# Constants made on the chip, buffers moved, and the last six stream items issued in gated pieces, in a decoder-block kernel on eight cores

### What is the reference?

```python
ada = silu(c) @ w_ada + b_ada           # shift1, scale1, gate1, shift2, scale2, gate2
u = rms_norm(x, norm1_g) * (1 + scale1) + shift1
aq, ak, av, mq, mk, mv, mo, mi, mf, gates = split(u @ w_in)
# branch A: three groups of dilated sliding-window attention, QK norm, relative bias,
#           groups merged by their softmax denominators
y_att = att @ w_att_out
# branch B: causal convolution of width 4 on mq, mk; mLSTM with input and forget gates mi, mf
h = rms_norm(mlstm(silu(conv(mq)), silu(conv(mk)), mv, mi, log_sigmoid(mf))) * sigmoid(mo)
y_ml = h @ w_ml_out
x = x + gate1 * ((sigmoid(gA) * y_att + sigmoid(gB) * y_ml) @ w_out)
u2 = rms_norm(x, norm2_g) * (1 + scale2) + shift2
x = x + gate2 * (square(relu(u2 @ w_ff1)) @ w_ff2)
```

### Which lines change?

Six things change together.

- `ident`, `stacked` and `flip` leave the constant input; GpSimd makes them in `cst` from `ones`.
- `ifhi`, `iflo` shrink from 128 to 40 columns per row and move to the place of `frow`; they are zeroed after `frow` has been stored.
- `yatt`, `ysum` and `hdn` move from 160.125 KB on to 152.125 KB on, so that the place at 160.125, where mkT lies first, isn't given back; the place at 104 comes free with `g_done` 8 and not 12; the late place at 152.125 goes.
- The product of the gate columns (`ifhi`, `iflo`) on TensorE comes after k0 and not before it, and its followers on VectorE and ScalarE are put later.
- The transposes of the gate rows (`e_turned`) come after qa.
- The last six items are issued in pieces: five in halves, the last in quarters, and each piece waits for the landing of the third piece ahead of it (the very first piece, for that of the item two ahead).

```diff
-HALVED = 3
+END_PIECES = 4
+HALVES = 5
+FIRST_HALF = NS - 1 - HALVES
...
-        (80, -1, "free", nth("gb", 0)), (191.125, -1, "early", nth("qb", 0)), (160.125, nth("v0", 0) - 0.2, "mscores", nth("gb", 3)),
+        (80, -1, "free", nth("gb", 0)), (191.125, -1, "early", nth("qb", 0)), (160.125, nth("v0", 0) - 0.2, "mscores", NP + 2),
...
-        (96, nth("mv0", 0), "g2", NP + 2), (104, nth("mv0", 0), "g2", NP + 2), (112, nth("mv0", 0), "g2", NP + 2),
-        (144.125, nth("mv0", 0), "nq", NP + 2), (152.125, nth("mv0", 0), "nq", NP + 2),
+        (96, nth("mv0", 0), "g2", NP + 2), (104, nth("gb", 1) + 0.5, "g1", NP + 2), (112, nth("mv0", 0), "g2", NP + 2),
+        (144.125, nth("mv0", 0), "nq", NP + 2),
...
-    yatt = at("yatt", 160.125, [P, DC, OWN])
-    ysum = at("ysum", 162.125, [P, DC, OWN])
-    hdn = at("hdn", 164.125, [P, 2, DC, OWN])
+    yatt = at("yatt", 152.125, [P, DC, OWN])
+    ysum = at("ysum", 154.125, [P, DC, OWN])
+    hdn = at("hdn", 156.125, [P, 2, DC, OWN])
...
-            sp.dma_start(cst[:], cst_in).then_inc(cst_landed, 16)
+            sp.dma_start(cst[:, Z_COLS:], cst_in).then_inc(cst_landed, 16)
...
-                if n < NS - HALVED:
+                if n < FIRST_HALF:
                     sp.dma_start(wraw[q][:], stream[n]).then_inc(landed[q], 16)
+                elif n < NS - 1:
+                    m, width = n - FIRST_HALF, PE_ELEMS // 2
+                    if m == 0:
+                        item_landed(sp, n - 2)
+                    elif m == 1:
+                        item_landed(sp, n - 2)
+                    else:
+                        second_landed(sp, n - 2)
+                    sp.dma_start(wraw[q][:, 0:width], stream[n, :, 0:width]).then_inc(landed[q], 16)
+                    if m >= 1:
+                        item_landed(sp, n - 1)
+                    sp.dma_start(wraw[q][:, width:], stream[n, :, width:]).then_inc(part_landed[m], 16)
                 else:
-                    cut = PE_ELEMS // 4 * (3 if n == NS - 1 else 2)
-                    sp.dma_start(wraw[q][:, 0:cut], stream[n, :, 0:cut]).then_inc(landed[q], 16)
-                    sp.dma_start(wraw[q][:, cut:], stream[n, :, cut:]).then_inc(rest_landed[n - NS + HALVED], 16)
+                    width = PE_ELEMS // END_PIECES
+                    for i in range(END_PIECES):
+                        if i == 0:
+                            second_landed(sp, n - 2)
+                        elif i == 1:
+                            item_landed(sp, n - 1)
+                        elif i == 3:
+                            second_landed(sp, n - 1)
+                        piece = slice(i * width, (i + 1) * width)
+                        sp.dma_start(wraw[q][:, piece], stream[n, :, piece]).then_inc(
+                            rest_landed[i - 1] if i else landed[q], 16)
...
+            pool.wait_ge(consts_set, 1)
+            diagonal(ident, 0, -1).then_inc(pool_made, 1)
+            diagonal(flip[:, 0:OWN], 1 - OWN, 1)
+            diagonal(flip[:, OWN:], 1 - P, 1)
+            pool.wait_ge(pool_made, 1)
+            G.tensor_tensor(stacked, ident[:, 0:OWN], ident[:, OWN:], ALU.add)
```

More of the change, by code:

```diff
@@ L275, in block_kernel @@
     k1sq = at("k1sq", 187.125, [P, AH, DH])
-    ifhi = at("ifhi", 160.125, [P, DC, P], F32R)
-    iflo = at("iflo", 164.125, [P, DC, P], F32R)
+    ifhi = at("ifhi", 183.125, [P, DC, 32 + MLH], F32R)
+    iflo = at("iflo", 184.375, [P, DC, 32 + MLH], F32R)
     mkT = at("mkT", 160.125, [P, MLH // 2, SEQ])
-    yatt = at("yatt", 160.125, [P, DC, OWN])
-    ysum = at("ysum", 162.125, [P, DC, OWN])
-    hdn = at("hdn", 164.125, [P, 2, DC, OWN])
+    yatt = at("yatt", 152.125, [P, DC, OWN])
+    ysum = at("ysum", 154.125, [P, DC, OWN])
+    hdn = at("hdn", 156.125, [P, 2, DC, OWN])
     ybuf = at("ybuf", 168.125, [P, 2, PN])
@@ L391, in block_kernel @@
         cst_landed = sem("cst_landed")
-        x_landed = [sem(f"x{i}_landed") for i in range(DC // 2)]
+        part_landed = [sem(f"part{i}_landed") for i in range(HALVES)]
         oh_landed = sem("oh_landed")
@@ L395, in block_kernel @@
         landed = [sem(f"place{k}_landed") for k in range(len(wraw))]
-        rest_landed = [sem(f"rest{i}_landed") for i in range(HALVED)]
+        rest_landed = [sem(f"end_piece{i}_landed") for i in range(1, END_PIECES)]
         frow_stored = sem("frow_stored")
@@ L412, in block_kernel @@
         ada_columns = sem("ada_columns")
-        xown_copied = sem("xown_copied")
+        pool_made = sem("pool_made")
         x_squared = sem("x_squared")
@@ L541, in item_landed, with second_landed @@
             eng.wait_ge(landed[PLACE[n]], 16 * (TURN_OF_PLACE[n] + 1))
+        def second_landed(eng, n):
+            m = n - FIRST_HALF
+            eng.wait_ge(part_landed[m], 32 if m < DC // 2 else 16)
         def taken_up(eng, n):
@@ L572, in _ @@
         def _(sp):
-            sp.dma_start(cst[:], cst_in).then_inc(cst_landed, 16)
+            sp.dma_start(cst[:, Z_COLS:], cst_in).then_inc(cst_landed, 16)
             for d in range(0, DC, 2):
-                sp.dma_start(xT[:, d:d + 2, :], xT_in[:, d:d + 2, :]).then_inc(x_landed[d // 2], 16)
+                sp.dma_start(xT[:, d:d + 2, :], xT_in[:, d:d + 2, :]).then_inc(part_landed[d // 2], 16)
             for n in range(NS):
@@ L603, in _ @@
                         block_done(sp, "v0")
+                    elif event == "g1":
+                        sp.wait_ge(g_done, 8)
                     elif event == "g2":
@@ L634, in _, with diagonal @@
             G = nc.gpsimd
-            for part in x_landed:
+            def diagonal(at, base, slope):
+                return G.affine_select(out=at, in_=ones[:, 0:at.shape[1]], compare_op=ALU.is_equal, fill=0.0, base=base,
+                                       pattern=[[slope, at.shape[1]]], channel_multiplier=1)
+            pool.wait_ge(consts_set, 1)
[4 more added lines that the diff above has]
+            G.tensor_tensor(stacked, ident[:, 0:OWN], ident[:, OWN:], ALU.add)
+            for part in part_landed[:DC // 2]:
                 pool.wait_ge(part, 16)
-            G.tensor_copy(xown[:], xT[:].rearrange("p d (i r) -> p d i r", r=8)[:, :, :, 7]).then_inc(xown_copied, 1)
+            G.tensor_copy(xown[:], xT[:].rearrange("p d (i r) -> p d i r", r=8)[:, :, :, 7]).then_inc(pool_made, 1)
             pool.wait_ge(if_hi, 1)
@@ L682, in _ @@
             for e in range(DC // 2):
-                act.wait_ge(x_landed[e], 16)
+                act.wait_ge(part_landed[e], 16)
                 if e >= 2:
@@ L693, in _ @@
             act.dma_start(f_dram.ap(), frow[:]).then_inc(frow_stored, 16)
[L694 to L697, removed]
             act.wait_ge(consts_set, 1)
@@ L718, in _ @@
                 high("k0", d)
+            act.wait_ge(if_landed, 16)
+            act.wait_ge(if_zeroed, 1)
+            A.copy(ifhi[:, :, 0:MLH], if_raw[:, :, 0:MLH])
+            A.copy(ifhi[:, :, 32:32 + MLH], if_raw[:, :, MLH:]).then_inc(if_hi, 1)
             for c in range(4):
                 act.wait_ge(conv_summed, c + 1)
-                if c == 0:
-                    act.wait_ge(if_product, 1)
                 A.activation(mkT[:, c, :], cacc[:, c, :], ACT.Sigmoid).then_inc(conv_sigmoid, 1)
@@ L728, in _ @@
                 high("k1", d)
-            act.wait_ge(lf_abs, 1)
-            link(A.activation(rows[32:40, 1, :], rows[32:40, 1, :], ACT.Exp, scale=-1.0))
-            A.activation(rows[32:40, 1, :], rows[32:40, 1, :], ACT.Ln, bias=1.0).then_inc(lf_log, 1)
             for d in range(PK):
@@ L760, in _ @@
             A.copy(late_row, ps[:, 6, :]).then_inc(ada_copied, 1)
+            act.wait_ge(lf_abs, 1)
+            link(A.activation(rows[32:40, 1, :], rows[32:40, 1, :], ACT.Exp, scale=-1.0))
+            A.activation(rows[32:40, 1, :], rows[32:40, 1, :], ACT.Ln, bias=1.0).then_inc(lf_log, 1)
             for d in range(PK, DC):
@@ L766, in _ @@
                 high("v1", d)
-            act.wait_ge(e_columns, 1)
-            A.activation(em4, em4, ACT.Exp).then_inc(em_exp, 1)
             block_done(act, "k1")
@@ L785, in _ @@
             square_heads(0, "qa")
+            act.wait_ge(e_columns, 1)
+            A.activation(em4, em4, ACT.Exp).then_inc(em_exp, 1)
             rstd_heads(0)
@@ L906, in _ @@
             V.memset(qbd[:], 0.0)
-            V.memset(ifhi[:].bitcast(F32), 0.0)
-            V.memset(iflo[:].bitcast(F32), 0.0).then_inc(if_zeroed, 1)
             V.memset(eps, EPS).then_inc(consts_set, 1)
@@ L1009, in _ @@
                 low("mq", d)
-            dve.wait_ge(xown_copied, 1)
+            dve.wait_ge(pool_made, 2)
             V.memset(cpad[:, :, 0:TAPS - 1], 0.0).then_inc(cpad_zeroed, 1)
+            dve.wait_ge(frow_stored, 16)
+            V.memset(ifhi[:].bitcast(F32), 0.0)
+            V.memset(iflo[:].bitcast(F32), 0.0).then_inc(if_zeroed, 1)
             for d in range(PK):
@@ L1032, in _ @@
                             ALU.add).then_inc(mq_summed, 1)
+            for d in range(PK):
```

(49 more changed lines are left out.)

### What does the profiler show before the change?

One profiled execution on the slowest core, in us unless ns is written; L12 is line 12 of the kernel. 1 busy time (PEld: TensorE's weight loads), 2 busy tenths in 40 slices (PEclk: granted clock), 3 DMA queues, 4 the chain that ended last, 5 costly groups with the idle time before them and its releaser, 6 DMA issues.

```text
span 346.1 us, 4617 instructions; the slowest of 8 cores (344.2 to 346.1 us)
## 1 busy us (share of the span) xinstructions
PE 313.7 (91%) x1899; PEld 185.0 (53%) x1899; DVE 154.2 (45%) x273; ACT 91.2 (26%) x176; POOL 12.1 (4%) x13
## 2 busy tenths in 40 slices
PE   4869999999999999989999899999997999766675
PEld 0437778776668933574359679793346333211212
DVE  4346555874988663469547821124125110100102
ACT  2552323324266642452330511110402010000000
POOL 0100000200000030005000000000000000000000
PEclk9989999999999999999999999999999999999999
DMA  7999999999999999999999999999999999999991
GB/s 195 314 332 351 338 332 344 286 363 323 330 347 348 340 345 343 344 347 329 337 307 335 360 338 341 346 339 351 338 327 326 340 348 340 347 342 340 332 286 71
DMA packets 17225, 112.81 MB, mean 326 GB/s; under 512 B 2183, under 2 KB 2823, under 8 KB 4276
## 3 DMA queue, kind: packets, MB, share of 16 engines
q1 hardware_dynamic: 16992, 112.20, 96.2%
q10 hardware_dynamic: 212, 0.32, 0.3%
HBM read 112.18 MB, written 0.33 MB: 325 GB/s over the span
## 4 chain that ended last, share of the span: by engine, by line
PE 76%; DMA 18%; ACT 2%; DVE 2%; issue 1%; ACTq 0%; DVEq 0%
PE ps L1393 19%; DMA wraw<-in_stream 17%; PE ps L1343 11%; PE ps L1344 9%; PE ps L1345 9%; PE ps L1445 3%; PE ps L1305 3%; PE ps L1329 2%; PE ps L1581 2%; PE ps L1468 1%; PE ps L1456 1%; DMA oh<-in_oh 1%; PE ps L1653 1%; PE ps L1475 1%; PE ps L1539 1%
## 5 line engine op out<-in xcount | busy, mean ns | idle before, releaser
L980 DVE COPY ybuf<-ps 128x512 f32<-128x512 f32 x13 | 9.0, 692 | 71.1 <-PE ps L1393 69.6
L1343 PE MATMUL ps<-uhi,wparts 128*128 128x512 f32 (+1 forms) x96 | 36.3, 378 | 3.0 <-DVE ulo L951 3.0
L1393 PE MATMUL ps<-wraw,ust 128*64 128x512 f32 x160 | 37.0, 596 | 0.0
L1393 PE MATMUL ps<-wraw,hdn 128*64 128x512 f32 x112 | 26.6, 601 | 9.0 <-DMA wraw<-in_stream 8.9
L1344 PE MATMUL ps<-ulo,wparts 128*128 128x512 f32 (+1 forms) x96 | 34.2, 357 | 0.0
L1345 PE MATMUL ps<-uhi,wparts 128*128 128x512 f32 (+1 forms) x96 | 34.2, 356 | 0.0
L1393 PE MATMUL ps<-wraw,u 128*64 128x512 f32 x128 | 29.0, 596 | 4.6 <-DMA wraw<-in_stream 4.4
L902 DVE TENSOR_TENSOR wparts<-wraw,wparts 128x512 fp32r<-128x512 f32 x40 | 28.1, 732 | 6.4 <-ACT wparts L675 6.3
L675 ACT CAST wparts<-wraw 128x512 fp32r<-128x512 f32 x40 | 23.1, 617 | 22.6 <-DMA wraw<-in_stream 13.0
L1343 PEld LDWEIGHTS ps<-uhi,wparts 128*128 128x128 f32 x96 | 18.1, 189 | 14.4 <-issue 11.3
L1393 PEld LDWEIGHTS ps<-wraw,ust 128*64 128x64 f32 x160 | 11.5, 136 | 19.9 <-issue 19.9
(11 more groups left out here) (291 smaller groups left out, 495.3 us busy)
## 6 DMA issues: line engine op xcount, KB each, us to landing
wraw<-in_stream SPq DMA_DIRECT2D x101, 1024.0 KB, 23.6
xT<-in_xT SPq DMA_DIRECT2D x4, 512.0 KB, 8.1
wraw<-in_stream SPq DMA_DIRECT2D x4, 512.0 KB, 30.6
wraw<-in_stream SPq DMA_DIRECT2D x1, 768.0 KB, 24.5
stage<-toeplitz_rows SPq DMA_DIRECT2D x4, 96.0 KB, 23.0
wraw<-in_stream SPq DMA_DIRECT2D x1, 256.0 KB, 22.3
out_own<-obuf SPq DMA_DIRECT2D x2, 128.0 KB, 1.7
cst<-in_cst SPq DMA_DIRECT2D x1, 230.0 KB, 4.2
```

The lines of the kernel that those rows point to most:

```text
L980: V.tensor_copy(ybuf[:, e % 2, :], ps[:, BANKS[b], :]).then_inc(y_copied, 1)
L1343: T.matmul(o, ah, bh, start=start, stop=False)
L1393: last = T.matmul(ps[side * OWN:(side + 1) * OWN, BANKS[b], :], st[:, row if k0 is None else k0 + k, :], wraw[q][:, c0:c0 + PN], start=row ...
```

### How long did it take before?

| what | value |
|---|---|
| time, median of 3 runs | 350.08 us (348.94 to 350.35) |
| the profiled execution's own time | 347.81 us |
| its span on the slowest core | 346.1 us (cores: 344.2 to 346.1) |
| PE busy | 313.7 us, 91% |
| DVE, ACT, POOL busy | 154.2, 91.2, 12.1 us |
| bytes moved by DMA | 112.81 MB, mean 326 GB/s |
| chain that ended last | PE 76%, DMA 18% |

### What happened to the run time?

New time over old: 1.0146, so slower.

| what | before | after |
|---|---|---|
| time, median of 4 runs each | 349.70 us | 354.61 us (353.90 to 355.23) |
| ratio, 95% interval | | 1.0146 (1.0122 to 1.0171) |
| profiled execution, span of the slowest core | 346.1 us | 352.2 us (cores: 349.0 to 352.2) |
| PE busy | 313.7 us | 328.6 us |
| bytes moved by DMA | 112.81 MB | 112.65 MB |

The change made the kernel slower by 1.46%, 4.9 us. Here and in the experiments a time is the median of all executions and a ratio is over the fast ones alone; without the slow executions, in which the cores of one die take longer at a lower granted clock, no median moves by more than 1.4 us and no conclusion turns, though in the second series the kernel before and the one with the old tail then rest on one execution each.

What follows compares the result with a forecast made beforehand. The prediction took the weight stream over DMA to bound the kernel: 350.1 us less 0.5 us for fewer constant bytes at the front and 1.5 us for a more even tail gave 348.1 us, range 345.8 to 350.8 us.

Steps and rivals of the forecast that it cites:

- The stream of weights is the bound: Whole kernel: DMA engines at 9 tenths or more in slices 2 to 37, so only bytes and full-rate time count.
- 164 KB less at the front, 0.5 us: Front: three matrices made on GpSimd save 164 KB of constants, 0.5 us at 334 GB/s, moving everything behind up.
- An engine that is ahead waits and the late ones run faster meanwhile: Tail: gates hold back engines ahead; a busy engine moves 25.8 GB/s with 57% active, against 21.3 with all.
- Half of the 3.1 us of the uneven end is won: Tail, 334 to 340.9 us: 1.03 MB too little moved, 3.1 us; gates win half, 1.5 us.
- the way to the other side: First gate: engines some 7 us apart, over half run dry; loses 3 us instead of winning 1.5, giving 352 us.
- Issuing fits, since an issue takes 0.57 us against 1.5 us of transfer: Tail: issuing 512 KB into an empty queue takes 0.57 us against 1.5 us of transfer, so issuing fits.
- Reordering, later gate product and moved buffers are worth nothing: VectorE and TensorE work and buffer places: behind a queue that never runs empty, so given nothing.

Runs made afterwards that it cites:

- second series: Follow-up runs on another chip: whole change, tail put back, new tail alone on the kernel before, first gate alone; the kernel before took 356.79 us.
- old tail: Changed kernel with its tail put back, last three items cut in two and issued without waits: 350.91 us in the first series, 352.98 us in the second series.
- first series: Follow-up runs on one chip: tail put back, pieces without gates, gates eight pieces deep; the kernel before took 355.86 us, the whole change was not run.

### Why was the prediction wrong?

The outcome: 354.61 us against 349.70 us, 1.46% slower; predicted were 348.1 us, a range of 345.8 to 350.8 us and a chance of 0.14 for slower. **The main cause is the waits in the tail: the last six items of the weight stream (1 MB each), issued piece by piece, each piece waiting for the landing of the third piece ahead, with about 1.5 MB in flight.** In the two traces both kernels moved 334 GB/s up to 312 us, and the whole distance of 5.7 us between the last landings arises behind that: 4.6 us in a stretch of 10.7 us before the first gated piece gets going (190 GB/s against 336), 1.1 us after it. In a second series of runs the kernel with only the tail put back took 352.98 us and the whole change beside it 356.36 us; the new tail alone on the kernel before took 359.09 us against 356.79 us. On cores 0 to 3 there, whose clock was 1.00 from 60 to 128 us as in the two traces, these differences are 4.4 and 5.0 us. With the same pieces and only the first wait kept, the time was 353.88 us.

- *The stream of weights is the bound.* Right in the two traces: the DMA share is 0.99 up to 312 us in both kernels. It didn't hold in the later series, see the last point.
- *164 KB less at the front, 0.5 us.* The bytes fell by 0.16 MB (112.81 to 112.65). The first item of the stream is issued at 3.17 us against 3.56 us, 0.4 us earlier; that this reaches the end isn't seen alone in any run.
- *An engine that is ahead waits and the late ones run faster meanwhile.* The mechanism is there: after the change, 74 GB/s at a share of 0.18 is 26 GB/s for each busy engine, against 21.3 with all active (other cores' engines stood too at that time). But faster by a fifth is little when 13 of 16 stand.
- *Half of the 3.1 us of the uneven end is won.* **This is the step that failed.** Nothing was won: the stretch behind the first gate ran at 255 GB/s, below even the 267 GB/s of the old, uneven end. Two things had been judged wrongly. First, the engines were 7 us apart at the end (in the trace before they run out from 334 to 341 us), which is 2.4 MB at 340 GB/s; a gate that asks for the landing of a piece asks for the slowest engine, and with 1 MB in flight behind it most others are dry by then. In the trace after they run out from 312 to 322 us, and one engine of 16 is busy when the gate opens. That was named as the way to the other side and taken as unlikely; it is what happened, but its loss of 3 us (352.6 us by the prediction's own terms, not 352) was too small as well. Second, the waits behind the first gate held the rate down, as the next point says.
- *Issuing fits, since an issue takes 0.57 us against 1.5 us of transfer.* The issue is even shorter, 0.33 us. But it isn't the time that counts. From issue to landing 512 KB took 6.0 us, and three pieces in flight (1.57 million bytes) in 6.0 us are 262 GB/s; measured were 255. The two numbers are tied: the 6.0 us hold the time behind the pieces ahead, and with 4 MB in flight a piece took 13.7 us. So it is an estimate from these figures that 340 GB/s wanted 2 MB in flight, or 4.4 MB with the distance of the engines; depths between 1.5 and 4 MB were not run. In the first series of runs the kernel took 351.97 us with waits eight pieces deep (4 MB), 350.91 us with the old tail and 352.10 us with the same pieces and no waits.
- *Reordering, later gate product and moved buffers are worth nothing.* Right in the two traces (334 GB/s up to 312 us in both). In the two later series, in which the kernel before was 6 to 7 us slower, all but the tail gained 3.8 to 4.9 us, 1.0% to 1.4% (352.98 against 356.79 us, 350.91 against 355.86 us), and in one of them the whole change came out even with the kernel before (356.36 and 356.79 us). So the 1.46% belong to the conditions in which the stream never starved. That the waits cost is common to both, 3.4 us in the series in which the whole change and the old tail were run.

The Trainium skill's page "DMA: Bandwidth & Descriptors", section "Why a DMA increments its semaphore by 16 and not by 1", says that the engines of one transfer finish independently and the semaphore counts them; the first gate agrees, as it opens when the share is 0.06, one engine of 16. The same page, under "Anatomy of one DMA — SWDGE (gpsimd) path", gives about 2 us of fixed cost for a transfer, for another issue path than this kernel's. An estimate from that page, 2 us beside 1.5 us of transfer, makes 3.5 us for a piece alone; three pieces in flight at 340 GB/s leave each 4.6 us, so by it three would suffice. Here a piece took 6.0 us, and the measurement decides.

What stays open: how much of the gain in the later series comes from the moved places and how much from the order of the work (the trace only places it, around 230 us), and why 4 MB in flight, without a hole, gives no gain over the old tail. Nor was the old tail run beside the change in the first comparison; there the traces alone place the loss. The later series ran on two chips, but that the chip, and not the hour, made the lower clock isn't shown.

### What carries over to other kernels?

Before a transfer is made to wait for the landing of an earlier one, take the time from issue to landing (not that of the issue, and not bytes by rate) and the distance between the first and the last DMA engine to run out; the bytes in flight should cover both, by estimate 2 MB and 2.4 MB here, where 1.5 MB cost 3.4 us and 4 MB nothing that could be seen. An uneven end looks like time to be won (3 us here), but closing it by gates means that the engines ahead stand earlier instead; neither depth tried here won anything. A stream that is bound by DMA in one series can be starved by TensorE in the next: look at the granted clock of every core before a reordering is called worthless, and compare the two halves of the chip apart, as the slowest core can be one on which the effect doesn't show.

### What did the runs show of the hardware?

- The DMA engines of one core drift apart in a queue that is never empty: up to 7 us after 340 us of stream before the change, and some 10 us at the first gate (312 to 322 us). After a stretch in which the queue was empty they start together again: a core whose share was 0.00 at 118 us had no hole at the gate that cost another core of the same execution more than half of its rate (141 GB/s), and a core whose share was 0.00 from 230 to 232 us had none either (352 GB/s).
- A busy engine moved 21.3 GB/s with all 16 active and 26 GB/s with three active, while engines of the other cores stood too.
- After an issue at 320.31 us to engines that stood, the share stayed at 0.06 up to 322 us.
- The granted clock of one and the same kernel differs between series of runs. The kernel before had 0.975 to 0.994 in its profiled execution; in the two later series its cores had 0.91 to 0.98 (one execution with 0.83 left aside), and it was 6 to 7 us slower (355.9 and 356.8 us). The mean alone doesn't tell whether the stream starves: the changed kernel had 0.92 to 0.99 in the first comparison, and no dip from 100 to 128 us in its profile.
